# Hymba-style layer on one core: the state scan one tile ahead between three projection blocks per step, parts of the router's work in another order

### What does this kernel compute?

```python
# SEQ 512, D_MODEL 1024, 8 SSD heads x 64 (D_STATE 128, chunks of 128), 8 query heads x 64, 32 experts, top 4
u = rmsnorm(x, norm_mix_g); proj = u @ w_in          # z, xbc, dt, q, k, v
# SSD group, per chunk of 128 tokens:
decay = exp(where(causal, a_cum[l] - a_cum[s], -inf))
y_diag = (cb * decay) @ xdt                           # cb = C B^T
states = B^T @ (decay_to_end * xdt)
h_state = h_state * chunk_decay + states              # from chunk to chunk
y_off = (C @ h_state_prev) * exp(a_cum)
y_ssd = rmsnorm((y_diag + y_off + x * d_skip) * silu(z), ssd_norm_g)
y_attn = rmsnorm(sliding_window_attention(q, k, v), attn_norm_g)
h = x + concat([y_ssd, y_attn]) @ w_out
u = rmsnorm(h, norm_ffn_g)
logits = u @ w_router + b_router; top 4, softmax -> gates
h = h + sum_e gate_e * (clamped_swiglu(u @ w1[e] + b1[e]) @ w2[e] + b2[e])
y = rmsnorm(h, norm_final_g)
```

### Which lines change?

On TensorE the scan is split into its turns, its decay products and its output products. Tile 0's turns and first decay product are issued ahead of the attention turns; each later step is: output of tile c, a job, the turn of the mixer tile c-1, the turns and the first decay product of tile c+1, a job, the second decay product, a job. The state product goes to bank 2 and no longer shares bank 6 with the decay products; jobs alternate between banks 0 and 1. The turn of the last mixer tile follows the turn of h's tile 0, directly ahead of jobs 14 and 15. On VectorE the router's low parts of expert slots 1 and 2 are taken apart (slot 2's to the start of the expert pass, behind both constants calls), b2's low part moves behind the gates' low part, and tiles 2 and 3 of u are made behind the gates. SyncE's list is as before. The diff:

```diff
@@ -389,12 +389,12 @@
 
 
         JOBS = [(0, t) for t in range(TT)] + [(1, t) for t in range(TT)] + \
-               [(2, 0), (2, 1), (2, 2), (3, 0), (3, 1), (3, 2), (2, 3), (3, 3)]
-        JOB_BANK = [j % 3 for j in range(11)] + [4, 5, 6, 3, 7]
-
-        TURN = (0, 2, 6)
-
-        def router_act(act, smix_high):
+               [(2 + i, t) for t in range(TT) for i in range(2)]
+        JOB_BANK = [j % 2 for j in range(14)] + [4, 5]
+
+        TURN = (6, 2, 0)
+
+        def router_act(act, smix_high, squares_of, norm):
             A_ = nc.scalar.activation
             done = [0]
 
@@ -415,12 +415,15 @@
                     A_(h_t[t % 2][:, 4 * i:4 * i + 4, :].rearrange("p k t -> p (k t)"),
                        bank[TURN[t % 3] + i], ACT.Copy).then_inc(h_t_made, 1)
 
-            for t in range(TT - 1):
-                square(0, t)
+            squares_of(TT - 1)
+            for i in range(2):
+                square(i, 0)
+            norm(TT - 1)
+            turned(0)
             smix_high(TT - 1)
-            for t in range(TT - 1):
-                square(1, t)
-            turned(0)
+            for t in range(1, TT - 1):
+                for i in range(2):
+                    square(i, t)
             square(0, TT - 1)
             expert0_high(act, 1)
             square(1, TT - 1)
@@ -441,19 +444,20 @@
 
         def router_dve(dve, mark, step, steps):
             V = nc.vector
-            for m in (1, 2):
+            def early_low(m):
                 low_of(dve, EXPERT_SLOT[m], LEAD + m + 1, (LEAD + m) % SPLITS)
-            dve.wait_ge(b2_hi_done, 1)
-            V.tensor_tensor(b2_hl[2 * E:3 * E, :], b2_sb[2 * E:3 * E, :],
-                            b2_hl[2 * E:3 * E, :].bitcast(F32), ALU.subtract).then_inc(b2_lo_done, 1)
+
+            def tokens(first, last):
+                for t in range(first, last):
+                    V.scalar_tensor_tensor(u2[t][:, :], h[:, t, :], rms2[:, t:t + 1], ffn_g[:, :],
+                                           ALU.mult, ALU.mult).then_inc(u_made, 1)
+
             dve.wait_ge(h_ssq, 2 * TT)
             step(V.tensor_tensor(rms2[:, :], ssq2[:, 0:TT], ssq2[:, TT:2 * TT], ALU.add))
             V.tensor_scalar(rms2[:, :], rms2[:, :], 1.0 / D, EPS, ALU.mult, ALU.add).then_inc(h_mean, 1)
+            early_low(1)
             dve.wait_ge(h_rms, 1)
-            for t in range(TT):
-                V.scalar_tensor_tensor(u2[t][:, :], h[:, t, :], rms2[:, t:t + 1], ffn_g[:, :],
-                                       ALU.mult, ALU.mult).then_inc(u_made, 1)
-
+            tokens(0, 2)
             dve.wait_ge(logit_ps, TT)
             t3 = lambda a, w: a.rearrange("p (t e) -> p t e", t=TT)
             step(V.tensor_tensor(t3(logits[:, :], E), t3(bank[4][:, 0:TT * E], E),
@@ -497,6 +501,7 @@
                                  AX.X, ALU.add))
             V.tensor_copy(gates3[:, :, 1:3, :], gates3[:, :, 0:1, :].to_broadcast([P, TT, 2, E])
                           ).then_inc(gates_made, 1)
+            tokens(2, TT)
             dve.wait_ge(rhs_filled, 4)
             mark(V.tensor_copy(slot_rhs[:, :, :, 1], gates3[:, :, 0, :]))
             dve.wait_ge(pos_ps, 1)
@@ -506,7 +511,7 @@
             step(V.tensor_reduce(n_max[:, :], bank[5][:, TT * E:TT * E + E], AX.X, ALU.max))
             V.tensor_copy(n_max_u[:, :], n_max[:, :]).then_inc(count_made, 1)
 
-        def router_pe(pe, job):
+        def router_pe(pe, job, smix_turn):
             MM = nc.tensor.matmul
 
             def turn(t):
@@ -515,10 +520,13 @@
                                               h[:, t, P * k:P * k + P], ident)
                 ins.then_inc(h_t_ps, 1)
 
-            pe.wait_ge(h_made, 12)
+            pe.wait_ge(y_read, TT)
+            pe.wait_ge(h_made, 10)
             turn(0)
+            smix_turn(TT - 1)
+            job(14)
             job(15)
-            pe.wait_ge(h_made, 15)
+            pe.wait_ge(smix_lo_done, TT)
             turn(1)
             pe.wait_ge(h_made, 16)
             turn(2)
@@ -913,11 +921,16 @@
                         dve.wait_ge(gates_hi_made, 1)
                         V.tensor_tensor(gates_hl[E:2 * E, :], bank[6][E:2 * E, :],
                                         f(gates_hl[E:2 * E, :]), ALU.subtract).then_inc(gates_t_made, 1)
+                        dve.wait_ge(b2_hi_done, 1)
+                        V.tensor_tensor(b2_hl[2 * E:3 * E, :], b2_sb[2 * E:3 * E, :],
+                                        f(b2_hl[2 * E:3 * E, :]), ALU.subtract
+                                        ).then_inc(b2_lo_done, 1)
                     if first and e == 1:
                         constants(0)
                     slot_scalars(e, base + e)
                 if first:
                     constants(2)
+                    low_of(dve, EXPERT_SLOT[2], LEAD + 3, (LEAD + 2) % SPLITS)
                     bias_low()
                 select(0, 0)
                 for j in range(EARLY * first, 4):
@@ -1279,7 +1292,6 @@
                 pool.wait_ge(tok_made, 2 * c + 1)
                 if c:
                     pool.wait_ge(y_ps, c)
-                    pool.wait_ge(y_read, c)
                 xt = x_toks[c % 2][:, :].rearrange("p (h d) -> p h d", h=HEADS)
 
                 def per_head(a):
@@ -1291,6 +1303,8 @@
                 pool.wait_ge(xs_made, 3 * c + 1)
                 nc.gpsimd.tensor_tensor(o3(xdd), o3(xdt), per_head(dend[:, 8 * c:8 * c + 8]),
                                         ALU.mult).then_inc(xs_made, 1)
+                if c:
+                    pool.wait_ge(y_read, c)
                 nc.gpsimd.tensor_tensor(o3(xskip), xt, per_head(v["d_skip"]), ALU.mult
                                         ).then_inc(xs_made, 1)
                 if c:
@@ -1427,11 +1441,12 @@
                     attn_squares(3)
             attn_norm(3)
             z_silu(1)
-            for k in range(4):
-                act.wait_ge(amix_ps, k + 1)
-                A_(amix_hi[:, k, :], bank[4 + k][:, :], ACT.Copy, scale=v["mix_g"][:, 4 + k:5 + k]
-                   ).then_inc(amix_hi_done, 1)
-            high(11)
+
+            def amix_high():
+                for k in range(4):
+                    act.wait_ge(amix_ps, k + 1)
+                    A_(amix_hi[:, k, :], bank[k][:, :], ACT.Copy, scale=v["mix_g"][:, 4 + k:5 + k]
+                       ).then_inc(amix_hi_done, 1)
 
             def scan(c, q):
                 if q == 0:
@@ -1468,22 +1483,24 @@
                     A_(smix_hi[:, k, P * c:P * c + P], bank[3][:, P * k:P * k + P], ACT.Copy,
                        scale=v["mix_g"][:, k:k + 1]).then_inc(smix_hi_done, 1)
 
-            for c in range(TT):
-                scan(c, 0)
-                scan(c, 1)
+            scan(0, 0)
+            scan(0, 1)
+            amix_high()
+            scan(0, 2)
+            high(11)
+            for c in range(TT - 1):
+                scan(c + 1, 0)
+                scan(c + 1, 1)
+                squares_of(c)
                 if c == 1:
                     high(12)
-                if c == 3:
-                    expert0_high(act, 0)
                 if c:
-                    squares_of(c - 1)
-                scan(c, 2)
-                if c:
-                    norm(c - 1)
                     smix_high(c - 1)
-            squares_of(TT - 1)
-            norm(TT - 1)
-            router_act(act, smix_high)
+                scan(c + 1, 2)
+                norm(c)
+            expert0_high(act, 0)
+            smix_high(TT - 2)
+            router_act(act, smix_high, squares_of, norm)
             moe_act(act)
 
 
@@ -1666,7 +1683,7 @@
                     if c == 0:
                         step(V.tensor_tensor(y_tmp[:, :], bank[7][:, :], xskip[:, :], ALU.add))
                     else:
-                        step(V.tensor_tensor(h3(y_tmp[:, :]), h3(bank[6][:, :]),
+                        step(V.tensor_tensor(h3(y_tmp[:, :]), h3(bank[2][:, :]),
                                              per_head(eacum[:, 8 * c:8 * c + 8]), ALU.mult))
                         step(V.tensor_tensor(y_tmp[:, :], y_tmp[:, :], bank[7][:, :], ALU.add))
                         step(V.tensor_tensor(y_tmp[:, :], y_tmp[:, :], xskip[:, :], ALU.add))
@@ -1704,13 +1721,15 @@
                     softmax_out(15)
                     attn_mean(3)
 
+            dve.wait_ge(cum_exp, 3)
+            scan(0, 1)
             for k in range(4):
                 dve.wait_ge(amix_hi_done, k + 1)
-                V.scalar_tensor_tensor(amix_lo[:, k, :], bank[4 + k][:, :], v["mix_g"][:, 4 + k:5 + k],
+                V.scalar_tensor_tensor(amix_lo[:, k, :], bank[k][:, :], v["mix_g"][:, 4 + k:5 + k],
                                        f(amix_hi[:, k, :]), ALU.mult, ALU.subtract
                                        ).then_inc(amix_lo_done, 1)
+            scan(0, 2)
             low(11)
-            dve.wait_ge(cum_exp, 3)
             dve.wait_ge(h_loaded, 16)
             dve.wait_ge(trash_stored, 16)
 
@@ -1733,27 +1752,27 @@
```

(172 more changed lines are left out.)

### Where does the old version spend its time?

One profiled execution on the slowest core, in us unless ns is written; L12 is line 12 of the kernel. 1 busy time (PEld: TensorE's weight loads), 2 busy tenths in 40 slices (PEclk: granted clock), 3 DMA queues, 4 the chain that ended last, 5 costly groups with the idle time before them and its releaser, 6 DMA issues.

```text
span 1493.9 us, 20769 instructions
## 1 busy us (share of the span) xinstructions
PE 1432.2 (96%) x6878; PEld 1181.1 (79%) x6878; DVE 1234.9 (83%) x1267; ACT 996.0 (67%) x935; POOL 155.9 (10%) x100
## 2 busy tenths in 40 slices
PE   6999978799999999999999999999999999999996
PEld 4778866678888888888888888888888888888884
DVE  5376344779999999999988999999999999999986
ACT  5335633357777777777777777777777777777774
POOL 0000111001111111111111111111111111111101
PEclk9999999689999999999999999999999999999999
DMA  7311302889999999999999999999999999999954
GB/s 300 112 57 57 127 29 61 298 302 368 379 372 373 374 372 370 375 369 376 367 371 382 371 373 371 371 377 372 371 375 372 370 376 371 375 377 373 371 214 143
DMA packets 73734, 467.28 MB, mean 313 GB/s; under 512 B 9173, under 2 KB 10750, under 8 KB 23006
## 3 DMA queue, kind: packets, MB, share of 16 engines
q1 hardware_dynamic: 64622, 433.75, 75.9%
q0 software_dynamic: 9072, 33.03, 8.4%
HBM read 443.67 MB, written 23.08 MB: 312 GB/s over the span
## 4 chain that ended last, share of the span: by engine, by line
PE 91%; DVE 3%; ACT 2%; issue 1%; DMA 1%; POOL 0%; DVEq 0%; SPq 0%; ACTq 0%; POOLq 0%
PE psum L1014 24%; PE psum L1015 23%; PE psum L1020 23%; PE psum L1029 2%; PE psum L1051 2%; PE psum L1783 2%; PE psum L1059 2%; PE psum L1785 2%; PE psum L1784 2%; PE psum L1040 2%; PE psum L1773 1%; PE psum L1774 1%; PE psum L1775 1%; PE psum L1896 1%; PE psum L1870 1%
## 5 line engine op out<-in xcount | busy, mean ns | idle before, releaser
L587 DVE TENSOR_TENSOR w_lo<-ring,w_hi 128x2048 fp32r<-128x2048 f32 x384 | 876.3, 2289 | 101.1 <-ACT w_hi L578 100.6
L578 ACT ACTIVATE w_hi<-ring 128x2048 fp32r<-128x2048 f32 x384 | 735.4, 1916 | 144.5 <-PE psum L1020 142.9
L1014 PE MATMUL psum<-w_hi,xe_hi 128*128 128x512 f32 x1024 | 410.3, 401 | 0.9 <-issue 0.9
L1015 PE MATMUL psum<-w_hi,xe_lo 128*128 128x512 f32 x1024 | 401.7, 392 | 0.0
L1020 PE MATMUL psum<-w_lo,xe_hi 128*128 128x512 f32 x1024 | 275.6, 391 | 0.2 <-DVE w_lo L587 0.2
L1020 PEld LDWEIGHTS psum<-w_lo,xe_hi 128*128 128x128 f32 x1024 | 192.2, 188 | 42.5 <-DVE w_lo L587 0.6
L1014 PEld LDWEIGHTS psum<-w_hi,xe_hi 128*128 128x128 f32 x1024 | 193.0, 188 | 41.5 <-issue 1.6
L1015 PEld LDWEIGHTS psum<-w_hi,xe_lo 128*128 128x128 f32 x1024 | 193.1, 189 | 39.5
L1014 PE MATMUL psum<-w_hi,hid_hi 128*128 128x512 f32 x512 | 205.7, 402 | 1.4 <-DVE hid_lo L855 1.4
L1015 PE MATMUL psum<-w_hi,hid_lo 128*128 128x512 f32 x512 | 200.0, 391 | 0.0
L1020 PE MATMUL psum<-w_lo,hid_hi 128*128 128x512 f32 x512 | 137.2, 390 | 0.0
(11 more groups left out here) (267 smaller groups left out, 1376.6 us busy)
## 6 DMA issues: line engine op xcount, KB each, us to landing
ring<-stream SPq DMA_DIRECT2D x399, 1024.0 KB, 7.2
acc_dram<-h SPq DMA_DIRECT2D x5, 512.0 KB, 5.5
h<-x SPq DMA_DIRECT2D x1, 2048.0 KB, 7.7
u_dram<-u SPq DMA_DIRECT2D x4, 512.0 KB, 8.1
fin<-acc_dram SPq DMA_DIRECT2D x4, 512.0 KB, 6.4
y<-fin SPq DMA_DIRECT2D x4, 512.0 KB, 2.6
bias_flipped<-band_dram SPq DMA_DIRECT2D x1, 1024.0 KB
b_raw<-b SPq DMA_DIRECT2D x4, 256.0 KB, 7.8
```

Source lines behind the costliest of these rows:

```text
L578: nc.scalar.activation(w_hi[parts][:, :], ring[ringslot][:, :], ACT.Copy).then_inc(hi_done, 1)
L587: nc.vector.tensor_tensor(w_lo[parts][:, :], ring[ringslot][:, :], w_hi[parts][:, :].bitcast(F32), ALU.subtract).then_inc(lo_done, 1)
L1014: MM(outs[n], xh[:, k0 + i, :], wh[:, i, cols], start=(first and i == 0), stop=False)
L1015: MM(outs[n], xl[:, k0 + i, :], wh[:, i, cols], start=False, stop=False)
```

### How long did it take before?

| | before |
|---|---|
| median of 3 runs | 1490.33 us (1489.32 to 1491.76) |
| profiled execution's own time | 1495.79 us |
| its span | 1493.9 us |
| PE / PEld busy | 96% / 79% |
| DVE / ACT / POOL busy | 83% / 67% / 10% |
| chain that ended last | PE 91%, DVE 3%, ACT 2% |

### Did it help?

Slower: a run takes 0.83% more time than it did.

| | before | after |
|---|---|---|
| median | 1491.3 us (16 runs, 1489.3 to 1502.2) | 1504.0 us (16 runs, 1500.9 to 1509.2) |
| profiled execution's own time | 1495.79 us | 1504.86 us |
| span | 1493.9 us | 1503.0 us |
| ratio after / before | | 1.0083, 95% interval 1.0069 to 1.0098 |

The account below looks back on a forecast made before the run. The prediction took TensorE, with gaps, to pace the scan stage and the held u stores to delay the first expert product: 1490.3 + 18 lost - 13.5 gained = 1494.8 us, range 1487 to 1502.

Parts of the forecast that it names:

- 18 us lost in the router: Before the first expert product: the first gather, ending at 300.8 us before, would end near 318.5, losing 17.5 to 18 us.
- The low part ends 34 us behind the last addition to h, and the stores wait for it: Router: third expert slot's low part, ending at 274.7 us before, would end near 302.1, holding its reload and all u stores.
- The stores land about 10 us later: After that low part: u stores queue behind the reload, take 8.1 us to land, and end near 312 us.
- The gather takes 6.33 us as before: Before the first expert product: the first gather runs only after the u stores end near 312 us, taking 6.33 us.
- The scan stage gains 13 to 14 us: Scan stage: projection blocks cover nearly all of TensorE's 15 us of waits; some comes back, leaving 13 to 14 us gained.
- 2 us of work placed before the first job: Start of the scan stage: work placed before the first projection block gives 2 us, counted within the 13 to 14.
- one of 2.5 us: Scan stage: the last mixer tile, turned directly before the block needing it, exposes about 2.5 us of copies and low parts.
- The steadier clock: Scan stage: a steadier clock adds to the gain, counted within the 13 to 14 us with no size of its own.
- The experts make up nothing: Expert stage: TensorE is always busy there, so little of the loss before the first expert product is made up.
- The other way, 1486 us with the stores landing within 6 us and a gain of 18: Strongest alternative: u stores land within 6 us, loss 14, scan gain 18 through the clock, 1486 us; faster had chance 0.16.

### Why the prediction had the direction right and the size wrong

**Main cause.** The kernel is slower because the low part of the third expert slot was moved behind both constants calls on VectorE, while SyncE's list kept the reload that waits for it ahead of the stores of u. SyncE issues in order, so the stores, complete in SBUF at 274.6 us, were issued from 287.9 and the last landed at 299.0; the first gather started at 300.0, and the first expert's turns and its first product followed. With that one low part put back where it was, the changed kernel took 1481.1 us instead of 1504.0; with the low part left late but the stores ahead of the reload, 1484.6; with only this low part moved in the kernel before, 1511.8 instead of 1490.4. The rest of the change is a gain: 1481.1 against 1490.4 us. The Trainium skill ("Trainium Architecture — The Big Picture", Inside one NeuronCore) says that each engine has its own instruction stream and that engines are tied by semaphores alone. This trace agrees: the wait on the semaphore for the low part stopped everything behind it in SyncE's stream (13.3 us from the finished tiles to the first store), though the stores need nothing from that low part.

**The prediction, step by step.** It said 1494.8 us (range 1487 to 1502): 18 us lost in the router, 13.5 gained in the scan stage. The kernel took 1504.0, 9.2 us more. By the two profiles the router stretch accounts for 4.2 of these and the scan stage for 2.4; the rest of the kernel behind them for 1.7, and the kernel before had 1491.3 us and not the 1490.3 that the sum starts from.

- *The low part ends 34 us behind the last addition to h, and the stores wait for it:* the wait is right. The time is right by luck: 34.1 us were measured, against 33.9 in the estimate, but two errors cancel. The estimate took the two u rows behind the gates to cost nothing; with them put back ahead the low part ended 31.9 us behind the last addition, so they cost 2.2 us (VectorE waited 4.6 us for the logits, so leaving them out there had saved nothing). And with only the low part moved in the kernel before it ended 32.4 us behind, 1.5 us earlier than estimated. The estimate had left out that VectorE, with this low part off its list, comes to the router's next work sooner: 5.2 us behind the last addition instead of 6.6.
- *The stores land about 10 us later:* too short. From the low part's end to the gather's start it was 12.5 us in the changed kernel and in the kernel before with that low part late. SyncE needed 2.4 us to issue the reload and three stores ahead of the last one, the last store landed in 9.2 us, and the gather started 1.0 us behind that. The estimate had 8.1 us for one store (the median before) and 1.8 for all the rest.
- *The gather takes 6.33 us as before:* too short, it took 8.3. Before, it was issued 0.9 us ahead of the first store of h to the accumulator, and the second gather came 3.3 us behind the first. Now those stores and a reload (296.9 and 296.6 us) were issued ahead of the gather (300.0), and the second gather came 1.6 us behind it, as both had been held; all of them moved bytes beside it. With the stores of u ahead of the reload, and the accumulator's only at 291.9, the gather took 4.7 us. Which of the neighbours costs how much no run separates. Together these two terms make the router stretch cost 22.2 us and not 18.
- *The scan stage gains 13 to 14 us:* too much. It was 11.1 by the two profiles, and 9.5 to 12.6 over all profiled executions (101.7 and 100.1 us with the old order, 89.1 to 90.6 with the new). From the first job to the last addition it did fall, from 97.1 to 82.7 us. But the first job came 3.3 us later, 7.9 us behind the issue of the load of h and not 4.6. The prediction credited 2 us of work placed before the first job and named the exponentials ahead of the attention copies without a price. ScalarE took 3.2 us for what now stands there: two copies, a table load of 1.28 us and the exponentials. Of the waits for low parts it named one of 2.5 us; there are 6.4 us in three. The steadier clock that it counted on came from 160 to 233 us (granted 1.00) and not behind: 0.76 in 233 to 240 us and 0.61 in 246 to 252.
- *The experts make up nothing:* right. The experts' scatters follow each other by 36.6 us in both kernels, and each came 8.05 us later in the changed kernel's profile.
- *The other way, 1486 us with the stores landing within 6 us and a gain of 18:* neither half came, by the 12.5 us and the 11.1 above.

The Trainium skill ("ScalarE: Activation LUTs", What ACT_TABLE_LOAD costs) puts a table load at about 1283 ns with about 1380 ns of drain. The load of 1.28 us agrees. No drain shows here, and the measurement decides: the copy before the load ended at 166.61 us, the load ran from 166.62, and the exponential started at 167.92.

The step that failed most is the size of the 18 us: it took the landing time of one store and the time of one gather from the kernel before, where their neighbours were spread out. The runs showed 12.5 us instead of 9.9 from the release to the gather, and 8.3 instead of 6.33 for the gather. When the hold ended, all that stood behind it was issued within a few microseconds.

**Left open.** The stretch from the tokens' first low part to the end was 1191.1 us in the profile of before and 1192.8 after. In the experiments it was 1193.6 with the stores ahead of the reload, 1193.0 with the low part put back, 1191.1 with all u tiles early, and 1191.4 in the kernel before with the low part late. About 1 us of the difference lies at the end: from the start of the last group of products to the end it was 16.2 to 16.3 us in the three executions over 1192, with a granted clock of 0.53 to 0.58 at those products, and 15.2 to 15.3 us in the other three, with 1.00. The three long ones are exactly the kernels with two u rows behind the gates; whether that is chance these single executions don't show. The delay of the first job was read from the traces only; it was not undone in a run of its own.

### What carries over to other kernels?

When an instruction is moved on a compute engine, look for every in-order list that waits for its semaphore, and at what stands behind that wait: the engine that issues the transfers holds all of its later ones, needed or not (here for 13.3 us). Put transfers that the next stage waits for ahead of reloads that nobody needs for long. And price a released backlog as one: count from the release to the last landing (11.6 us here, for a 1 MB reload and four stores of 0.5 MB), with the time to issue each and with what starts beside it, instead of taking the median of one transfer (8.1 us). When such an estimate comes out right, undo its parts one by one all the same: here two errors, of 2.2 and 1.5 us, hid each other.

### What did the runs show of the hardware?

The same gather of one expert's rows, 0.5 MB, took 4.7 us with no store beside it, 5.6 and 6.3 us with the accumulator's stores issued about a microsecond after it, and 8.3 us with those stores and a 1 MB reload issued 3 us ahead of it and a second gather 1.6 us behind it (3.3 us or more in the others).

TensorE's granted clock fell after waits of 3.15 and 3.02 us in the changed kernel, and products were 0.43 us apart instead of 0.23, which is its 1.2 GHz level against 2.4; the job of twelve products behind the second wait took 5.2 us, and one at the full clock 2.9. But the same two waits (3.16 and 3.02 us) in the run with the stores ahead of the reload left the clock at 1.00 and the products 0.23 us apart. Such a wait did not by itself decide whether the clock fell.
